# Gates built in 48 tiles instead of 72, and the last 48 activation tiles stored as weighted products

### What is the reference?

```python
def block(xb):                                   # 128 tokens at a time
    q = (xb @ w_query).reshape(128, 8, 2, 128)
    s = jnp.einsum('chpd,hpnd->chpn', q, sub_keys)
    top_s, top_i = lax.top_k(s, 16)
    ...                                          # 16 experts (i, j) for each head
    g = jax.nn.softmax(best_s, axis=-1)
    u = expert_u[idx]
    act = jax.nn.gelu(jnp.einsum('cd,chkd->chk', xb, u), approximate=False)
    w = (g * act)
    return jnp.einsum('chk,chkd->cd', w, expert_v[idx])
```

### What was edited?

1. The gates are built in 48 tiles (28 to 75) instead of 72: six laps of eight tiles, two batches to a tile.
2. `A_d` changes its layout to (128 partitions, 128 tiles, 384), and holds only the 384 dense tokens. The 128 tokens of the slots go to a tensor of their own, `S_d`. A spill is now two stores (1536 and 512 bytes to a partition), and a group's activations are read as one piece of 12288 bytes for each partition instead of eight of 1536.
3. Tiles 80 to 127 (`WEIGHED` = 80) are weighted in the up part: GpSimd loads their gates, six groups of 1.5 MB, into the memory of `dense` (`G_up`), VectorE multiplies in place in `q` after `rest_of` of tile t + 2 (`weigh_up`), and the spill waits for that. In the down part these tiles have no gates to load and no `weigh`; ScalarE and VectorE make `w_hi` and `w_lo` from the loaded products.
4. As `dense` is in use until the end of the up part, GpSimd fetches the first eight rows of the slots after the last `weigh_up`, and the cells after them.
5. The first group of the down part (tiles 0 to 7) is loaded ahead of the last eight tiles of the up part instead of after the last store. The later groups wait for `w_done` instead of `full_done`.

```diff
-    FIRST, MIDDLE, LAST = 28, 72, 28
+    FIRST, MIDDLE, WEIGHED = 28, 48, 80
...
+        flat = dense[:].rearrange("p b j c -> p (b j c)")
+        G_up = [flat[:, b * GT * DTOK:(b + 1) * GT * DTOK] for b in range(2)]
...
+                def spill(tile, e, upto=None):
+                    if upto is None:
+                        sp.wait_ge(kept, tile + (U0 + 1))
+                    else:
+                        sp.wait_ge(weighed, upto)
+                    sp.dma_start(A_d[:, bass.ds(tile, 1), :].rearrange("p o n -> p (o n)"), q[:, e, 0:DTOK]).then_inc(a_stored[e], 16)
+                    sp.dma_start(S_d[bass.ds(tile, 1)].rearrange("o p n -> p (o n)"), q[:, e, DTOK:TOK]).then_inc(a_stored[e], 16)
...
-                def group(g, gp, first=False):
+                def group(g, gp, first=False, gates=True):
                     if not first:
-                        sp.wait_ge(full_done, GT * g - GT)
+                        sp.wait_ge(w_done, GT * g - GT)
+                    if gates:
+                        sp.dma_start(G[gp].rearrange("p (s n) -> p s n", s=SUBS),
+                                     G_d[:, :, bass.ds(g * (GT * SUB), GT * SUB)]).then_inc(g_in[gp], 16)
+                    sp.dma_start(act_in[gp].rearrange("p (n c) -> p n c", n=GT), A_d[:, bass.ds(GT * g, GT), :]).then_inc(a_in[gp], 16)
...
                 for b in range(2):
                     sp.wait_ge(g_stored[b], 16 * (SUBS // 2))
-                    sp.wait_ge(a_stored[b], 16 * (TILES // 2))
                 group(0, 0, True)
+                for t in range(TILES - 8, TILES):
+                    u_load(t + U0, t, t % 4)
+                    spill(t - BEHIND, (t - BEHIND) % 2, t - BEHIND - WEIGHED + 1)
+                for t in range(TILES - BEHIND, TILES):
+                    if t < TILES - BEHIND + 4:
+                        v_load(t - TILES + BEHIND, t - TILES + BEHIND)
+                    spill(t, t % 2, t - WEIGHED + 1)
                 sp.wait_ge(projected, BLOCKS)
                 group(1, 1, True)
...
@@ gpsimd
-                pool.wait_ge(named, 2)
                 for b in range(2):
                     pool.wait_ge(g_stored[b], 16 * (SUBS // 2))
+                for g in range(WEIGHED // GT, GROUPS):
+                    done = GT * g - GT - WEIGHED
+                    if done > 0:
+                        pool.wait_ge(weighed, done)
+                    pool.dma_start(G_up[g % 2].rearrange("p (s n) -> p s n", s=SUBS),
+                                   G_d[:, :, g * GT * SUB:(g + 1) * GT * SUB]).then_inc(gates_up[g % 2], 16)
+                pool.wait_ge(named, 2)
+                pool.wait_ge(weighed, TILES - WEIGHED)
                 for s in range(AHEAD):
                     fetch_row(s)
...
@@ scalar
+                with act.Fori(WEIGHED // (2 * GT), GROUPS // 2) as i:
+                    for gp in range(2):
+                        act.wait_ge(a_in[gp], 16 * i + 16)
+                        for t in range(GT):
+                            v = 2 * GT * i + (GT * gp + t)
+                            V(v, t % 4, 64 * i + 16 * ((V0 + GT * gp + t) // 4 + 1))
+                            act.activation(w_hi[:, t % 2, :], act_in[gp][:, t * DTOK:(t + 1) * DTOK], ACT.Copy).then_inc(w_hi_done, 1)
...
@@ vector
+                def weigh_up(t):
+                    g, c = divmod(t, GT)
+                    if c == 0:
+                        dve.wait_ge(gates_up[g % 2], 16 * ((g - WEIGHED // GT) // 2 + 1))
+                    dve.wait_ge(kept, U0 + t + 1)
+                    a = q[:, t % 2, 0:DTOK].rearrange("p (s c) -> p s c", c=SUB)
+                    dve.tensor_tensor(a, a, G_up[g % 2].rearrange("p (s j c) -> p s j c", j=GT, c=SUB)[:, :, c, :], ALU.mult).then_inc(weighed, 1)
+
+                for t in range(FIRST + MIDDLE, TILES):
+                    if t + Q < TILES:
+                        rest_of(U0 + t + Q, (t + Q) % 4)
+                    if t >= WEIGHED:
+                        weigh_up(t)
...
-                    if v + 1 < TILES:
+                    if v + 1 < WEIGHED:
                         weigh(v + 1)
```

More of the change, by code:

```diff
@@ L938, in _ @@
                         spill(t - BEHIND, (t - BEHIND) % 2)
-                with sp.Fori(2, TILES // 4) as i:
+                turn = (WEIGHED + BEHIND) // 4
+                with sp.Fori(2, turn) as i:
                     for r in range(4):
@@ L943, in _ @@
                 for r in range(4):
-                    v_load(r, r)
-                    spill(TILES - BEHIND + r, (TILES - BEHIND + r) % 2)
-                spill(TILES - 1, (TILES - 1) % 2)
+                    u_load(4 * turn + r + U0, 4 * turn + r, r)
+                    t = 4 * turn + r - BEHIND
+                    spill(t, t % 2, t - WEIGHED + 1 if t >= WEIGHED else None)
+                with sp.Fori(turn + 1, TILES // 4 - 2) as i:
+                    for r in range(4):
+                        u_load(4 * i + (r + U0), 4 * i + r, r)
+                        spill(4 * i + (r - BEHIND), (r - BEHIND) % 2, 4 * i + (r - BEHIND - WEIGHED + 1))
                 for b in range(2):
                     sp.wait_ge(g_stored[b], 16 * (SUBS // 2))
-                    sp.wait_ge(a_stored[b], 16 * (TILES // 2))
                 group(0, 0, True)
+                for t in range(TILES - 8, TILES):
[5 more added lines that the diff above has]
+                    spill(t, t % 2, t - WEIGHED + 1)
                 sp.wait_ge(projected, BLOCKS)
@@ L954, in _, with pair @@
                     v_load(t, t % 4)
-                with sp.Fori(1, GROUPS // 2) as i:
+                def pair(i, gates):
                     for gp in range(2):
-                        group(2 * i + gp, gp)
+                        group(2 * i + gp, gp, gates=gates)
                         for t in range(GT):
                             v_load(2 * GT * i + (GT * gp + t), t % 4)
+                with sp.Fori(1, WEIGHED // (2 * GT)) as i:
+                    pair(i, True)
+                with sp.Fori(WEIGHED // (2 * GT), GROUPS // 2) as i:
+                    pair(i, False)
             @block.gpsimd
@@ L1089, in _ @@
                         gates(2 * t + 1)
-                for t in range(FIRST + MIDDLE, TILES):
-                    tile(U0 + t, t)
+                with pe.Fori((FIRST + MIDDLE) // 4, TILES // 4) as i:
+                    for r in range(4):
+                        tile(4 * i + (U0 + r), r)
                 pe.wait_ge(evicted, DTOK // BATCH + BANK_FREE)
@@ L1170, in _ @@
                     lap(i)
-                for t in range(FIRST + MIDDLE, TILES):
-                    n = U0 + t + Q
-                    split(n, n % 4, 16 * (n // 4 + 1))
-                    gelu(U0 + t, t, 16 * (t // 2))
+                with act.Fori((FIRST + MIDDLE) // 4, TILES // 4) as i:
+                    for r in range(4):
+                        split(4 * i + (U0 + r + Q), (r + Q) % 4, 16 * i + 16 * ((U0 + r + Q) // 4 + 1))
+                        gelu(4 * i + (U0 + r), r, 64 * i + 32 * (r // 2))
                 def weights_hi(v, r, first=False):
@@ L1186, in _ @@
                     weights_hi(v, v)
[L1187 removed]
+                with act.Fori(1, WEIGHED // 4) as i:
                     for r in range(4):
@@ L1328, in _ @@
                 lap(LAPS - 1, True)
-                for t in range(FIRST + MIDDLE + Q, TILES):
-                    rest_of(U0 + t, (U0 + t) % 4)
+                def weigh_up(t):
[10 more added lines that the diff above has]
+                        weigh_up(t)
                 def weigh(v):
```

36 lines of the change are left out of this document (16 added, 20 removed).

### Where does the old version spend its time?

The page is one execution under the profiler, slowest core; times in us unless marked ns, Lnnn a source line. Parts: engine busy times, 40 slices in busy tenths (PEclk is TensorE's granted clock), DMA queues, the critical chain, the costliest instruction groups (busy, mean ns, idle before and its releaser), DMA issues. The chain is left out here.

```text
span 2590.7 us, 32999 instructions
## 1 busy us (share of the span) xinstructions
PE 2388.6 (92%) x11707; PEld 2031.0 (78%) x11707; DVE 1439.9 (56%) x2496; ACT 819.5 (32%) x1234; POOL 672.1 (26%) x496
## 2 busy tenths in 40 slices
PE   5968977999999999999969999999977998899999
PEld 4746765888888888888869999999964776688877
DVE  4467535899655555542227777777766552533322
ACT  2243432222333333332223333333323242333311
POOL 5039801345200000001046576674200300000000
PEclk8988978999999999999989999999998798899999
DMA  6213302234454544546457999999823101233222
GB/s 219 83 64 114 106 33 89 82 127 145 133 184 154 180 172 163 186 147 239 146 191 264 321 324 314 317 346 339 299 85 108 45 1 57 73 97 97 93 84 92
DMA packets 149617, 408.89 MB, mean 158 GB/s; under 512 B 16416, under 2 KB 58272, under 8 KB 147616
## 3 DMA queue, kind: packets, MB, share of 16 engines
q1 hardware_dynamic: 125280, 315.52, 36.7%
q0 software_dynamic: 24256, 92.36, 9.6%
HBM read 347.00 MB, written 60.82 MB: 157 GB/s over the span
## 5 line engine op out<-in xcount | busy, mean ns | idle before, releaser
L1206 DVE TENSOR_TENSOR p_lo<-p_raw,p_hi 128x1024 fp32r<-128x1024 f32 x230 | 281.6, 1225 | 450.2 <-ACT p_hi L1107 329.3
L58 PE MATMUL ps<-p_h_hi,p_hi 128*128 128x512 f32 x1152 | 461.5, 401 | 11.7 <-DVE p_h_lo L197 10.9
L59 PE MATMUL ps<-p_h_lo,p_hi 128*128 128x512 f32 x1152 | 450.6, 391 | 0.0
L60 PE MATMUL ps<-p_h_hi,p_lo 128*128 128x512 f32 x1152 | 450.3, 391 | 0.0
L58 PE MATMUL ps<-p_w_hi,p_hi 128*128 128x384 f32 x1024 | 353.4, 345 | 50.8 <-DVE p_w_lo L1345 50.8
L59 PE MATMUL ps<-p_w_lo,p_hi 128*128 128x384 f32 x1024 | 351.3, 343 | 0.0
L60 PE MATMUL ps<-p_w_hi,p_lo 128*128 128x384 f32 x1024 | 350.9, 343 | 0.0
L1107 ACT ACTIVATE p_hi<-p_raw 128x1024 fp32r<-128x1024 f32 x144 | 152.4, 1058 | 423.9 <-PE ps L60 423.9
L58 PEld LDWEIGHTS ps<-p_h_hi,p_hi 128*128 128x128 f32 x1152 | 217.6, 189 | 59.2 <-issue 10.2
L1124 ACT ACTIVATE p_hi<-p_raw 128x1024 fp32r<-128x1024 f32 x126 | 133.6, 1061 | 390.3 <-PE ps L60 311.3
L60 PEld LDWEIGHTS ps<-p_h_hi,p_lo 128*128 128x128 f32 x1152 | 217.3, 189 | 45.7
(11 more groups left out here) (334 smaller groups left out, 3965.9 us busy)
## 6 DMA issues: line engine op xcount, KB each, us to landing
p_raw<-U_d SPq DMA_DIRECT2D x128, 512.0 KB, 3.6
p_raw<-V_d SPq DMA_DIRECT2D x128, 512.0 KB, 6.0
activations<-p_q SPq DMA_DIRECT2D x128, 256.0 KB, 2.0
a_w_raw<-w_ada_d SPq DMA_DIRECT2D x48, 512.0 KB, 3.6
gates<-p_dense POOLq DMA_DIRECT2D x12, 2048.0 KB, 9.1
f_raw<-w_gu_d SPq DMA_DIRECT2D x44, 512.0 KB, 3.5
p_big<-gates SPq DMA_DIRECT2D x8, 1536.0 KB, 12.5
p_big<-activations SPq DMA_DIRECT2D x8, 1536.0 KB, 17.6
```

Source lines behind the costliest of these rows:

```text
L58: pe.matmul(out, w_hi, x_hi, start=start, stop=False)
L59: pe.matmul(out, w_hi, x_lo, start=False, stop=False)
L60: return pe.matmul(out, w_lo, x_hi, start=False, stop=stop)
L1206: dve.tensor_tensor(lo[:, r % 2, :], raw[:, r, :], hi[:, r % 2, :].bitcast(F32), ALU.subtract).then_inc(lo_ready, 1)
```

### What were the times without the change?

| | us |
|---|---|
| median of three runs | 2586.29 (2580.61 to 2587.45) |
| the profiled execution: its own time | 2592.4 |
| the profiled execution: its span | 2590.7 |

### Faster or slower?

Faster: a run takes 1.7% less time than it did.

| | before | changed |
|---|---|---|
| median, us | 2586.87 | 2543.57 |
| lowest to highest | 2580.61 to 2587.62 | 2534.81 to 2548.80 |
| profiled execution, its own time | 2592.4 | 2534.81 |

The ratio is 0.9834 (95% interval 0.9803 to 0.9866), 43.3 us in the medians, inside the predicted range and clear of the 0.3% bound. The profiled execution was the fastest of its kernel, so its 57.6 us against the profiled one of before overstate the change.

A forecast was written before the change was run, and what follows sets the result against it. TensorE was taken to bound the up part; the down part lost 52 us to late load bursts and lowered clock, after a 19.7 us gap. 15.3 - 5.3 + 20 + 18.3 = 48.3 us gave 2538.0 us, range 2518 to 2563.

The forecast's parts named there:

- start gap: Between up and down parts: first group already loaded, so the 19.7 us gap shrinks to a chain; 15.3 us gained.
- up part, gates and weighting: Up part: gates in 48 tiles and the weighting products fit VectorE's slack; cost 0, kept at 0 to 3 us.
- V tile 4: Start of the down part: V tile 4 lands late behind group 1 and slot rows; costs 5.3 us, bounds 0 and 9.
- groups 2 to 9: Down part, still 3 MB a group: larger pieces load faster; 20 us gained, the middle between bounds 7 and 29.
- groups 10 to 15: Down part from tile 80: groups load 1.5 MB instead of 3, nothing left to wait for; 18.3 us gained.
- upper bound's mechanism: Groups 2 to 9: queues take turns by pieces, so 12 KB pieces end a load 3.5 us sooner; 29 us gained.
- lower bound, 0.8 us a load: Groups 2 to 9: transfer time alone, 0.8 us from each of eight stalls, 6 to 8 us with some clock.
- larger pieces win outright: Rival, chance 0.13: all stalls of groups 2 to 9 go, V tile 4 in time; 65 or 67 us gained, 2519 to 2521.
- upper end of 33 us for the first gates: Up part, tile 80: if GpSimd's load issue takes 16.5 us, first gates come at 33, still in time before 36.5.
- The up part breaks: Rival, chance 0.06: spill landings over 12 us make pairs of the last 48 up tiles wait; at 16 us, 2634.
- GpSimd sets the pace: Rival with burst staying, chance 0.22: row fetches lack their lead, groups 2 to 9 gain nothing or 7; 2558.
- The change hides nothing: Rival, chance 0.03: down-part stalls come from rows and V alone and return in tiles 80 to 127; near 2583.

The follow-up runs named there:

- layout_early: Kernel before with the new activation layout and first group loaded eight tiles before the up part's end; gates in 72 tiles, no weighting: 2542.19 us, 0.9813.
- v_first: Changed kernel with V tiles 4 and 5 loaded ahead of group 1 on SyncE: 2539.43 us, 0.9788.
- small_pieces: Changed kernel with activations laid out as (tile, partition, 384), so group loads have pieces of 1536 bytes again: 2562.32 us, 0.9853.
- spread_layout: Kernel before with new layout, early first group, and group loads split and issued earlier; gates in 72 tiles, no weighting: 2530.01 us, 0.9754.
- spread: Changed kernel with gates ahead of V tile 8g - 4, activations ahead of 8g - 2, V tiles 4 and 5 ahead of group 1: 2539.90 us, 0.9789.
- after_control: Changed kernel unaltered, measured beside the early-first-group layout, V-tiles-first and quarter-row kernels: 2543.08 us, 0.9800.
- after_again: Changed kernel unaltered, measured beside the layout-alone, 1536-byte-piece and late-first-group kernels: 2538.48 us, 0.9774.
- spread_small: Changed kernel with group loads split and issued earlier, V tiles 4 and 5 first, and activations in pieces of 1536 bytes: 2535.37 us, 0.9784.
- layout_only: Kernel before with the new activation layout and slot tensor alone; gates in 72 tiles, no weighting, first group late: 2564.75 us, 0.9856.
- late_group: Changed kernel with the first group of the down part loaded after the last store again: 2559.42 us, 0.9841.
- order_only: Kernel before with group loads split and issued earlier, V tiles 4 and 5 ahead of group 1; old layout, late first group, no weighting: 2544.21 us, 0.9814.

### Why the prediction held, and where its reasons were off

The terms are set against the profiled pair; the column on the right has the other two traces of the changed kernel.

| term | predicted | changed, profiled | the others |
|---|---|---|---|
| start gap | +15.3 | +15.4 | +15.4, +15.4 |
| up part, gates and weighting | 0 (0 to -3) | -1.8 | -1.9, -1.9 |
| V tile 4 | -5.3 (0 to -9) | -6.6 | -6.5, -4.5 |
| groups 2 to 9 | +20 (7 to 29) | +28.7 | +25.8, +21.4 |
| groups 10 to 15 | +18.3 | +19.6 | +18.0, +19.6 |

*The start* held in mechanism and size: `weigh` at 1319.1 and the first matmul 2.3 us later; the prediction had 1317.05 and 2.3, and 1.8 of the 2.1 us of difference come from the up part.

*The up part*, taken from the start of tile 24 to that of tile 120, is 612.4 us against 610.5. The loss lies at tile 28, which takes 9.0 us where the other tiles with two batches take 7.25. VectorE's timeline there, two successive `rest_of`:

```profile
685.34 1.23 DVE L1246 TENSOR_TENSOR p_lo<-p_raw,p_hi 128x1024 fp32r<-128x1024 f32 x1 [2.53 <-ACT p_hi L1140]
...
693.71 1.21 DVE L1246 TENSOR_TENSOR p_lo<-p_raw,p_hi 128x1024 fp32r<-128x1024 f32 x1
```

Between them stand twelve operations, four batches in a row, where a later tile has two. The prediction checked VectorE's slack in the steady state (1.51 us idle) and not the ramp. From tile 77 on a tile takes 5.44 us, and the last 28 as before, so the weighting costs nothing there, as said. The gates that GpSimd loads landed 10.5 us after issue in the median. SyncE's of before, 12.5, were loaded in the busier down part; the one load of gates that SyncE issues in the up part of the changed kernel, at 1250.4, landed after 10.1. The prediction weighed a rule of the Trainium skill ("SBUF — State Buffer", "SBUF: two separate sides"), by which a DMA issued from GpSimd starves for descriptors while VectorE uses both ports: no starving showed here.

*V tile 4*: `hi` starts at 1341.3, in the predicted window of 1340 to 1342, and costs 6.6 us. The prediction named the cause as the bytes ahead of it, 3 MB of its own queue and 4 MB of rows. layout_early has the same 3 MB but the rows already fetched, and no stall; v_first has the rows but not the 3 MB ahead of V tiles 4 and 5, and no stall there either, only 2.4 us at tile 5, whose successor stands behind the load. It takes both.

*Groups 2 to 9* is the term that was mis-sized: 20 taken, 21 to 29 found. Part of this is pace: at each execution's own pace between stalls the stretch lost 4.9, 5.6 and 12.2 us, before 31.4, so the stalls themselves gave 26.5, 25.8 and 19.2. I had put the value in the middle between transfer time alone and a full win by the sharing of the engines. small_pieces shows the piece's share: the whole of the 20 to 27 us. The upper bound's mechanism is therefore the one at work, in this order of the loads: it had a load end 3.5 us sooner, and activations landed 2.8 and 3.0 us sooner than before, but not in small_pieces. The lower bound, 0.8 us a load, stands on no row. What kept it from the rival (larger pieces win outright) were two to four stalls of 0.9 to 7.2 us in each execution, at different groups. The Trainium skill, "DMA: Bandwidth & Descriptors", "Queues, rings and completion order", with its turns packet by packet, points the same way, and the trace counts a packet of 12288 bytes for each large piece. But the runs don't show that this is how it works: no run changed the other queue's packets without its bytes, and large pieces may also help by the addresses that they run through.

*Groups 10 to 15*: right in size, in all three traces (the 1.3 us over 18.3 are pace, 4.16 a tile instead of 4.19). What the prediction missed is what it is worth as a part. Net of everything, weighting brought nothing that could be measured: layout_early matches the changed kernel, and spread_layout stands below spread. From the two traces, layout_early against the changed kernel: 10.1 us more in tiles 80 to 127 and 3.7 more in tiles 8 to 79, but 7.3 less in tiles 0 to 7 and a start 3.6 us earlier (a gap of 2.8, and no tile of 9.0 us), 2.9 in sum. What weighting saves at the end it pays at the start, through the rows' lost lead.

*The sum.* 48.3 were forecast. The terms above give 55.3 in the profiled execution, and the remaining 2.3 of 57.6 lie mostly behind the down part (665.2 us after it, 667.7 before). The medians give 43.3, as the profiled execution of before lay 5.5 us over its median and that of the changed kernel 8.8 under; so the median came near the forecast partly by luck, with one term 6 to 9 us larger than taken in two of three traces. Where the executions without a trace lost time can't be seen. The other traces show that stretches which the change doesn't touch can differ by that much: in after_control the stretch ahead of the expert layer ends at 429.4 instead of 418.5 us, and in after_again the time behind the down part is 654.3 instead of 665.2. The stretch ahead of the expert layer in the profiled execution and in after_control:

```profile
0.00:418.50 418.50, 331.99 (x1634) 253.87 (x1634) 211.38 (x361) 142.47 (x284) 177.93 (x167) 0.89 0.31 106
```

```profile
0.00:429.40 429.40, 343.55 (x1634) 263.65 (x1635) 209.40 (x361) 142.29 (x284) 177.97 (x167) 0.86 0.29 103
```

Same instructions, 11 us apart, and a granted clock of 0.86 against 0.89.

Two sums of the prediction don't come out. Its own bounds were given as 2529 to 2562; the terms around 2538 give 2524 to 2558, which the full range of 2518 to 2563 takes in all the same. And the upper end of 33 us for the first gates doesn't follow: 12.8 + 16.5 are 29.3 before any transfer, and with a landing of 12.5 behind the issue it would be 41.8, beyond the 36.5 at which TensorE waits. It didn't matter, as GpSimd issued its first two loads 1.1 us apart and the first landed 11.3 us after issue.

*The rivals.* "The up part breaks" did not come: ScalarE waited 2.6 us in all for a store. "GpSimd sets the pace" did not either: it waits 76.4 us for `y_tok` in the down part, so it is ahead of VectorE. Rows were late in v_first, spread and spread_small, without the stall at tile 4, by 5 to 8 us in sum, and in after_control: there VectorE stood 1.3 us for a row and 3.2 us with no releaser, and TensorE waited 1.8 us ahead of tile 23. "The change hides nothing" fell with the empty stretch after tile 80.

*The cause beneath.* The prediction said "a burst of 3 MB comes late though the mean would fit", and then priced its remedies as fewer bytes and larger pieces. The runs show a third that makes both needless: the place in the queue. A V tile is issued four tiles (16.8 us) ahead; behind 3 MB on a shared machine that is not enough, behind 1.5 MB it is, but for the 3 us of spread_small. Old layout and new order: no stall at any group, TensorE busy 545.10 of 545.10 us. The V tile is what came last: in all 13 stalls of the kernel before TensorE began 2.8 us after ScalarE had started `hi` of the V tile, as in the earlier trace rows. But the group was late too. From `weigh` TensorE needs 3.4 us there (a slot, `rest_of`, `w_lo`); with each V tile in time the groups alone would still have cost some 14 of the 31.1 us, an estimate from the starts of `weigh` at these stalls. The new order cures both, since it splits the burst and issues the halves four and two tiles earlier. No run moved the whole 3 MB earlier, or split it without moving it, so the shares of splitting and of lead stay open. I had read in the earlier trace rows that the V tile *behind* the load was 7.92 us late, and did not ask what it would be worth to put it elsewhere.

Open remain: why layout_only and late_group stall at more groups between 15 and 79 than layout_early and the changed kernel do, at the same pieces and the same order there (315.7 and 317.7 us against 304.4 to 311.7); why a tile without a stall takes 4.16, 4.19 or 4.24 us; and what moves the stretches around the expert layer by 11 us. No run addressed these.

### What carries over to other kernels?

When a small load is late, look first at what stands ahead of it in its own queue: splitting a burst and moving its halves forward between the small loads took about 25 changed lines here and was worth as much as a new layout, a new stage and less traffic together. Before you value a part of a change by the stalls that it removes, ask what it takes from the next stage (here the rows' lead of eight), and run the change without that part. And check the ramp of a loop as well as its steady state.

### What did the runs show of the chip?

- At a DMA share of 0.89 to 0.90 over 544 us TensorE never waited (spread_layout, order_only), while at 0.85 and 0.84 it stood without a matmul for 17 and 27 us (layout_only, small_pieces). The mean share of the engines doesn't tell whether they are the bound.
- The size of the pieces of one queue's load (1536 against 12288 bytes, 1.5 MB each) was worth 23.8 us in one order of the loads and nothing that could be measured in another.
- A stall's own wait is about half its price: at tiles 3 and 4 TensorE waited 3.6 us and the two tiles took 6.6 us longer than 2 x 4.16, at a granted clock of 0.81 over the stretch.
